# Projection and attention in one stage, with the scores made a second time keys first and normalised by a row of logarithms

### What is the reference?

```python
def axial_gqa_attention(h, w_qkv, q_gain, k_gain, w_o):
    qkv = h @ w_qkv                       # 512 x 1024 @ 1024 x 1536
    q, k, v = ...                         # 16, 4 and 4 heads of 64
    q = rmsnorm(q, q_gain)
    k = rmsnorm(k, k_gain)
    q = apply_axial_rope(q, cos, sin) * (HEAD_DIM ** -0.5)
    k = apply_axial_rope(k, cos, sin)
    scores = jnp.einsum('bkgqd,bksd->bkgqs', q_blk, kt)
    p = jax.nn.softmax(scores, axis=-1)
    o = jnp.einsum('bkgqs,bksd->bkgqd', p, vt)
    return o @ w_o
```

### Which lines change?

The stages "qkv" and "attn" become one. The keys and values are projected first, then the two chunks of queries; the last chunk is projected for tile 3 inside the first turn of the attention loop, and half of the heads' queries are normalised and rotated there too. Rotated queries and keys are split into a high and a low part (ScalarE rounds, GpSimd subtracts). A query tile is stacked as high and low part in the two halves of the partitions, the keys are held twice as high and as low part, and the scores are two fp32r matmuls. Their exponentials are used only for the sum. The same scores are then made again with keys along the partitions, again with two fp32r matmuls; the second has two more rows of contraction that add the least (negated) score and the logarithm of the sum of each query, which come there through a transpose and small DMAs between SBUF tiles. The exponential of that is the softmax in the layout which the matmul with the values needs, so the division, the 256 transposes and the copies of them are gone. Both slots of the output projection's first weights are split in this stage. The diff is cut; the parts left out are mostly the removed lines of the two stages above and the normalisation and rotation of the rows, regrouped by pairs of tiles.

```diff
     scale = float(A_DIM) ** -0.5
+    GROUP = A_HEADS // A_KV
+    LAST = A_HEADS + 3
...
-        def sb(name, shape, dtype=F32):
-            return ctx.enter_context(nc.sbuf_tensor("a_" + name, shape, dtype))
-
         o_region(nc, ctx, m, "a")
-        rot = sb("rot", [P, TT, 24, A_DIM])
-        v_tok = sb("v_tok", [P, TT, A_KV, 2, A_DIM])
-        q_t = sb("q_t", [P, 8, T])
-        k_t = sb("k_t", [P, A_KV, T])
-
-        with Stage(nc, "qkv") as S:
+        with Stage(nc, "attn") as S:
             ring = Ring(S, m, early)
...
+            rot = nc.alloc_sbuf_tensor_at("attn_rot", [P, 2, A_HEADS // 2, TT, 2, A_DIM], F32R, offset=m.o_at)
+            q_s = S.sb("q_s", [P, 4, T], F32R)
+            k_s = S.sb("k_s", [P, A_KV, T], F32R)
+            k_l = S.sb("k_l", [P, A_KV, T], F32R)
+            v_tok = S.sb("v_tok", [P, TT, A_KV, 2, A_DIM])
...
+            k_rot = nc.alloc_sbuf_tensor_at("attn_k_rot", [P, TT, A_KV, 4, A_DIM], F32R, offset=k_at)
+            raw = S.sb("raw", [P, TT, T])
+            q_c = S.sb("q_c", [P, 4, T], F32R)
...
+            def row_bank(c, t):
+                return m.bank[(t, 4 + t, t % 2)[c]]
...
+                out_early.load(sp, S, 3)
+                for h in range(A_HEADS):
+                    slot, loaded = h % 4, S.sem(f"q_c{h % 4}")
+                    sp.wait_ge(S.sem("q_moved"), h + 1)
+                    if h >= 4:
+                        sp.wait_ge(S.sem("scores_t"), TT * (h - 3))
+                    sp.dma_start(q_c[0:A_DIM, slot, :].bitcast(F32), q_s[0:A_DIM, h % 4, :].bitcast(F32)).then_inc(loaded, 16)
+                    sp.wait_ge(S.sem("c_lo"), h + 1)
+                    for part in range(2):
+                        sp.dma_start(q_c[A_DIM + part:A_DIM + part + 1, slot, :].bitcast(F32),
+                                     c_rows[0:TT, h % 2, part, :].bitcast(F32))\
+                            .then_inc(loaded, 16)
...
+                def rows(c, t, slot, first=0):
+                    bank = row_bank(c, t)
+                    for k4 in range(first, 4):
+                        k = 4 * slot + k4
+                        tokens, w = slice(t * P, (t + 1) * P), slice(k4 * T, (k4 + 1) * T)
+                        last = product3(nc, bank[:, :], m.h_hi[:, k, tokens], m.h_lo[:, k, tokens], ring.hi[:, slot, w],
+                                        ring.lo[:, slot, w], start=(k == 0), stop=(k == KD - 1))
+                    last.then_inc(S.sem(f"rows{slot}"), 1)
...
+                weights_of(1, 1)
+                for t in range(TT):
+                    rows(1, t, 1)
+                    if t == 1:
+                        pe.wait_ge(S.sem("row_lo"), TT)
+                        pe.wait_ge(S.sem("v_out"), TT)
+                        for kv in range(A_KV):
+                            for tt in range(TT):
+                                src = k_rot[:, tt, kv, 0:2, :].rearrange("p two d -> p (two d)")
+                                last = nc.tensor.matmul(m.bank[kv][:, tt * P:(tt + 1) * P], src, ident[:, :],
+                                                        start=True, stop=True)
+                            last.then_inc(S.sem("k_turned"), 1)
+                for kv in range(A_KV):
+                    pe.wait_ge(S.sem("k_moved"), kv + 1)
+                    for tt in range(TT):
+                        src = k_rot[:, tt, kv, 2:4, :].rearrange("p two d -> p (two d)")
+                        last = nc.tensor.matmul(m.bank[kv][:, tt * P:(tt + 1) * P], src, ident[:, :],
+                                                start=True, stop=True)
+                    last.then_inc(S.sem("k_turned"), 1)
+                weights_of(2, 0)
+                for t in range(2):
+                    pe.wait_ge(S.sem("k_moved"), A_KV + t + 1)
+                    rows(2, t, 0)
+                weights_of(2, 1)
+                for t in range(2):
+                    rows(2, t, 1)
+                pe.wait_ge(S.sem("raw_out"), 1)
+                rows(2, 2, 0)
+                rows(2, 2, 1)
...
+                def turn(h):
+                    pe.wait_ge(S.sem("row_lo"), TT * 2 if h < 8 else TT * 3)
+                    pe.wait_ge(S.sem("k_moved"), 2 * A_KV)
+                    if h >= 1:
+                        pe.wait_ge(S.sem("q_moved"), h)
+                    for t in range(TT):
+                        src = rot[:, h % 2, h // 2, t, :, :].rearrange("p two d -> p (two d)")
+                        last = nc.tensor.matmul(m.bank[2][:, t * P:(t + 1) * P], src, ident[:, :], start=True, stop=True)
+                    last.then_inc(S.sem("turned"), 1)
+                def scores(h, t):
+                    u, tokens = TT * h + t, slice(t * P, (t + 1) * P)
+                    pe.wait_ge(S.sem("q_moved"), h + 1)
+                    if u >= 2:
+                        pe.wait_ge(S.sem("summed"), u - 1)
+                    bank = m.bank[4 + u % 2]
+                    nc.tensor.matmul(bank[:, :], q_s[:, h % 4, tokens], k_s[:, h // GROUP, :], start=True, stop=False)
+                    nc.tensor.matmul(bank[:, :], q_s[:, h % 4, tokens], k_l[:, h // GROUP, :], start=False, stop=True)\
+                        .then_inc(S.sem("scores"), 1)
+                def turn_c(h):
+                    pe.wait_ge(S.sem("c_made"), h + 1)
+                    if h >= 1:
+                        pe.wait_ge(S.sem("c_lo"), h)
+                    nc.tensor.transpose(m.bank[3][0:TT, 0:P], c_col[:, TT * h:TT * h + TT], m.ident[:, :])\
+                        .then_inc(S.sem("c_turned"), 1)
+                def scores_t(h, st):
+                    v, keys = TT * h + st, slice(st * P, (st + 1) * P)
+                    if v < 2:
+                        pe.wait_ge(S.sem("k_copied"), 2)
+                        pe.wait_ge(S.sem("raw_out"), v + 3)
                     else:
-                        pe.wait_ge(S.sem("row_out"), 12)
-                    for j in range(4):
-                        src = rot[:, t, 8 * part + 2 * j:8 * part + 2 * j + 2, :].rearrange("p a d -> p (a d)")
-                        last = nc.tensor.transpose(m.bank[n % 4][:, j * P:(j + 1) * P], src, m.ident[:, :])
-                    last.then_inc(S.sem("turned"), 1)
+                        pe.wait_ge(S.sem("prob_made"), v - 1)
+                    bank = m.bank[v % 2]
+                    nc.tensor.matmul(bank[:, :], k_s[:, h // GROUP, keys], q_s[:, h % 4, :], start=True, stop=False)
+                    pe.wait_ge(S.sem(f"q_c{h % 4}"), 48 * (h // 4 + 1))
+                    nc.tensor.matmul(bank[:, :], k_c[0:A_DIM + 2, h // GROUP, keys], q_c[0:A_DIM + 2, h % 4, :],
+                                     start=False, stop=True).then_inc(S.sem("scores_t"), 1)
+                def weigh(h, st):
+                    if st == 0 and h >= 2:
+                        pe.wait_ge(S.sem("o_lo"), h - 1)
+                    pe.wait_ge(S.sem("prob_made"), TT * h + st + 1)
+                    nc.tensor.matmul(m.bank[6 + h % 2][:, :],
+                                     v_tok[:, st, h // GROUP, :, :].rearrange("p two d -> p (two d)"),
+                                     p_t[:, h % 2, st, :], start=(st == 0), stop=(st == TT - 1))\
+                        .then_inc(S.sem("weighed"), 1)
...
+                for i in range(LAST):
+                    if i + 1 < A_HEADS:
+                        turn(i + 1)
+                    for half in range(2):
+                        pair = (2 * half, 2 * half + 1)
+                        if 0 <= i - 2 < A_HEADS:
+                            for st in pair:
+                                scores_t(i - 2, st)
+                        if i < A_HEADS:
+                            for t in pair:
+                                scores(i, t)
+                        if i == 0:
+                            if half == 0:
+                                pe.wait_ge(S.sem("raw_out"), 2)
+                            rows(2, 3, half)
+                        if half == 0 and 0 <= i - 1 < A_HEADS:
+                            turn_c(i - 1)
+                        h = i - 3 if half == 0 else i - 2
+                        if 0 <= h < A_HEADS:
+                            for st in (2, 3) if half == 0 else (0, 1):
+                                weigh(h, st)
...
+                def row_roots(b):
+                    heads = 4 if b < 2 else 8
+                    act.wait_ge(S.sem("row_mean"), b + 1)
+                    nc.scalar.activation(stat[:, 2, :, 0:heads], stat[:, 1, :, 0:heads], ACT.Ln, bias=m.eps[:, 0:1])\
+                        .then_inc(S.sem("row_log"), 1)
+                    act.wait_ge(S.sem("row_log"), b + 1)
+                    nc.scalar.activation(stat[:, 3, :, 0:heads], stat[:, 2, :, 0:heads], ACT.Exp, scale=-0.5)\
+                        .then_inc(S.sem("row_root"), 1)
...
+                nc.scalar.preload_act_table_set("natural_log_exp_and_others")
...
+                def summed(h, t):
+                    u = TT * h + t
```

(191 more changed lines are left out.)

275 lines of the change are left out of this document (93 added, 182 removed).

### What does the profiler show before the change?

One profiled execution on the slowest core, in us unless ns is written; L12 is line 12 of the kernel. 1 busy time (PEld: TensorE's weight loads), 2 busy tenths in 40 slices (PEclk: granted clock), 3 DMA queues, 4 the chain that ended last, 5 costly groups with the idle time before them and its releaser, 6 DMA issues. The chain is left out here.

```text
span 4071.0 us, 46725 instructions
## 1 busy us (share of the span) xinstructions
PE 3904.8 (96%) x18344; PEld 3106.8 (76%) x18344; DVE 2245.6 (55%) x3068; ACT 1419.0 (35%) x1794; POOL 4.5 (0%) x13
## 2 busy tenths in 40 slices
PE   8999998999999999999899999979989999989998
PEld 6888853988888888784598888843777888877886
DVE  4435756555334443675666434577746763447763
ACT  4322421443322332341233332234344542334541
POOL 0000000000000000000000000000000000000000
PEclk9999999999999999999999999989999999999999
DMA  3222210003222222221001222200222222322222
GB/s 128 93 92 101 93 63 0 1 22 114 93 91 96 102 93 92 101 73 52 1 1 63 103 93 89 102 21 1 93 91 96 93 87 88 106 92 86 100 88 77
DMA packets 51509, 312.53 MB, mean 77 GB/s; under 512 B 6190, under 2 KB 6896, under 8 KB 23348
## 3 DMA queue, kind: packets, MB, share of 16 engines
q1 hardware_dynamic: 51380, 310.77, 22.1%
HBM read 308.65 MB, written 2.10 MB: 76 GB/s over the span
## 5 line engine op out<-in xcount | busy, mean ns | idle before, releaser
L145 PE MATMUL bank<-hidden_hi,w_hi 128*128 128x512 f32 x2688 | 1051.2, 391 | 23.7 <-DVE w_lo L181 12.9
L146 PE MATMUL bank<-hidden_lo,w_hi 128*128 128x512 f32 x2688 | 1047.3, 390 | 0.0
L147 PE MATMUL bank<-hidden_hi,w_lo 128*128 128x512 f32 x2688 | 1047.3, 390 | 0.0
L274 DVE TENSOR_TENSOR w_lo<-w_raw,w_hi 128x2048 fp32r<-128x2048 f32 (+1 forms) x277 | 570.6, 2060 | 389.8 <-ACT w_hi L269 382.4
L269 ACT ACTIVATE w_hi<-w_raw 128x2048 fp32r<-128x2048 f32 (+1 forms) x274 | 471.5, 1721 | 572.5 <-PE bank L147 525.9
L145 PEld LDWEIGHTS bank<-hidden_hi,w_hi 128*128 128x128 f32 x2688 | 505.4, 188 | 142.4 <-DVEq L261 14.9
L147 PEld LDWEIGHTS bank<-hidden_hi,w_lo 128*128 128x128 f32 x2688 | 505.5, 188 | 105.2
L146 PEld LDWEIGHTS bank<-hidden_lo,w_hi 128*128 128x128 f32 x2688 | 505.6, 188 | 104.5 <-issue 0.2
L145 PE MATMUL bank<-ffn_act_hi,w_hi 128*128 128x512 f32 x704 | 273.9, 389 | 0.0
L146 PE MATMUL bank<-ffn_act_lo,w_hi 128*128 128x512 f32 x704 | 273.9, 389 | 0.0
L147 PE MATMUL bank<-ffn_act_hi,w_lo 128*128 128x512 f32 x704 | 273.9, 389 | 0.0
(11 more groups left out here) (427 smaller groups left out, 5484.7 us busy)
## 6 DMA issues: line engine op xcount, KB each, us to landing
w_raw<-in_w_gu SPq DMA_DIRECT2D x132, 1024.0 KB, 4.8
w_raw<-in_w_down SPq DMA_DIRECT2D x96, 704.0 KB, 4.0
w_raw<-in_w_in SPq DMA_DIRECT2D x28, 1024.0 KB, 4.8
w_raw<-in_w_xattn SPq DMA_DIRECT2D x24, 1024.0 KB, 4.9
w_raw<-in_w_out SPq DMA_DIRECT2D x8, 1024.0 KB, 5.8
w_raw<-in_w_xattn_o SPq DMA_DIRECT2D x8, 1024.0 KB, 5.1
hyena_dft<-in_c_dft SPq DMA_DIRECT2D x6, 1024.0 KB, 10.0
w_raw<-in_w_qkv SPq DMA_DIRECT2D x6, 1024.0 KB, 4.8
```

The costliest lines, as they stand in the source:

```text
L145: nc.tensor.matmul(out, w_hi, x_hi, start=start, stop=False)
L146: nc.tensor.matmul(out, w_hi, x_lo, start=False, stop=False)
L147: return nc.tensor.matmul(out, w_lo, x_hi, start=False, stop=stop)
L274: nc.vector.tensor_tensor(self.lo[:, slot, 0:width], self.raw[:, slot, 0:width], self.hi[:, slot, 0:width].bitcast(F32), ALU.subtract)\
```

### How fast was the old version?

| | before |
|---|---|
| time, median of 3 runs | 4073.16 us (4072.24 to 4076.13) |
| the profiled execution, its own time | 4072.73 us |
| its span | 4071.0 us |
| granted TensorE clock, mean over the span | 0.983 |
| PE busy (TensorE matmuls) | 3904.8 us, 96% |
| DVE busy (VectorE) | 2245.6 us, 55% |
| ACT busy (ScalarE) | 1419.0 us, 35% |
| POOL busy (GpSimd) | 4.5 us |

### Did it help?

The kernel now needs 1.2% less time.

The kernel after takes 4029.93 us (median of 4 runs, 4027.7 to 4030.32), the kernel before 4073.94 us (4 runs, 4072.24 to 4076.13). The ratio is 0.988, with a 95% interval of 0.9864 to 0.9897. The profiled execution of after took 4029.81 us, its span is 4028.0 us against 4071.0.

The account below looks back on a forecast made before the run. ScalarE and VectorE together, no longer TensorE, were to set the loop at 8.5 us a head. Pieces of 38, 12, 20, 17, 119 and 14 made 220 us instead of 264; 2 more gave 46 off 4073: 4028, 8 in 10 4010 to 4052.

Parts of the forecast that it names:

- The forecast of the sum: Attention window, 264 us before: pieces 38, 12, 20, 17, 119 and 14 us make 220 us.
- the first turning of queries: Front of the attention: two projection chunks 38 us, turning of keys 12, most of the last chunk and turning 20.
- the first two turns: Start of the attention loop: its first two turns take 17 us.
- the next fourteen: Attention loop: fourteen full turns take 119 us, at 8.5 us a head.
- the tail: End of the attention, in which two heads are finished: 14 us.
- turning the keys with its waits: Front of the attention, after the first two projection chunks: turning of the keys with waits takes 12 us.
- the 24 early products: Start of the projection: products ahead of the 38 us counted for the first two projection chunks.
- who sets the loop: Attention loop: ScalarE and VectorE together set 8.5 us a head, no longer TensorE with its 7.6.
- the exponentials: ScalarE in the loop: two of 0.69 us and a read of 0.19, 1.57 a tile, 6.3 a head.
- A wait of ScalarE for a minimum: Loop: ScalarE waits about 1 us for VectorE, which lists two 0.69 us output copies ahead of the third minimum.
- 2 us from the second weight slot: Output projection's first weights: splitting the second slot ahead gives 2 us more, beyond the attention's 220 instead of 264.
- The way to a slower kernel: Loop: sums-to-rows path and exponential/logarithm changes exposed, 16 times 7 us, about 4139 us; slower by over 0.2%: 0.04.

### Why was the prediction right, and where it was not?

**The main cause.** TensorE set the old attention loop and sets the new one, and its time per head fell from 10.0 to 7.72 us. The larger part is the form of the first scores: one float32 matmul became two fp32r ones of stacked halves. Put into the old loop alone, this form made a head 8.44 us, which is all of the 0.39 us a tile that it takes off TensorE; taken out of the new loop alone, it put the head back to 9.97 us, and the kernel to 4067.0 us against 4029.9. So making the scores a second time, keys first, in place of the division and the transposes gained 0.72 us a head with fp32r scores (8.44 to 7.72) and next to nothing with float32 ones (10.0 to 9.97). What is not won in the loop is won in the front of the attention, where TensorE waited 17.0 us for the rotated rows and no longer does.

**Where 50 us come from.** The attention is 266.7 us before and 216.4 after. A kernel with the new loop, but with the last rows finished ahead of it, took 229.6. So running the loop over that row work is worth 13.2 us. The other 37.1 lie between before and that kernel: its loop, from the first matmul to the next stage, is 25.6 us shorter (161.1 to 135.5), and its front 11.5 (105.6 to 94.1). The front has the keys first and the rows regrouped by pairs; no run parts the two.

**The forecast of the sum was right, and the total in part by luck.** It had 220 us for the new attention instead of 264, and 4028 us in all; measured were 217, and 4029.9. By its own first and last matmuls the attention fell from 266.7 to 216.4 us, 50 us and not 44, and about 7 us were lost outside it, where the forecast had 2 us to gain: two errors that nearly offset each other. Its pieces were 70 us to the first turning of queries (70.8 measured), 17 for the first two turns (16.8), 119 for the next fourteen (114.0) and 14 for the tail (15.3). The first and the third agreement are in part luck. The fourteen turns were priced at 8.5 us each; the steady ones took 7.72, fourteen of which are 108 us, and the other 6 us went to the early turns, where TensorE waits for VectorE and is granted the half clock for a while. For the first piece the forecast allowed 12 us for turning the keys with its waits, of which the trace has 3.8 us of matmuls and about 2 of waits, and it left out of its sum the 24 early products, 5.4 us, and the half clock in the front (6.8 us, a cost of 3.4).

**The step that failed: who sets the loop.** The forecast took 7.6 us a head on TensorE, and then 8.5 because ScalarE and VectorE together would be slower. The trace has 7.72 us, with TensorE never idle in a steady turn, and ScalarE busy for 5.7 us of one and waiting for the rest. With one fp32r matmul of each tile left out a head took 6.80 us and the kernel 4020.1: all four matmuls of a head came back as time in the steady turns, which cannot be if another engine sets the pace. The terms that were mis-sized are the exponentials. The forecast priced both with the 0.69 us of the old one, which has a bias and an accumulated sum, and added 0.19 for the read of the sum: 1.57 us a tile. Two plain ones end 1.09 us after the first began, 0.55 each, and two with a sum begin 0.68 us apart, the read included (2754.41 and 2755.09 us of the timeline): 1.23 us a tile, 1.4 us a head less. A wait of ScalarE for a minimum, about 1 us, was booked as time of the loop, though it fell inside TensorE's 3.86 us for two tiles. And even with it the named terms do not make 8.5: 6.3, about 1, the logarithm (0.21 measured) and the copy of the row (0.25) are 7.8.

**The step that had no base: 2 us from the second weight slot.** The forecast took 2 us off for splitting it in this stage. Before as after, TensorE has one gap of 1.7 to 1.8 us ahead of the output projection, and then runs on: 88 matmuls in the first 20 us in both traces. Nothing was gained there: TensorE had not waited for that split before either.

**The term that was missing: the clock behind the attention.** The same 5262 matmuls behind it took 1202.4 us before and 1208.4 after. In seven kernels with this same code the length, less half of the time at the half clock, lies between 1177.2 and 1178.1 us (in an eighth, with 1.8 us of matmuls more, it is 1178.5). So in the two profiled executions 6 us of the 50 went back through the granted clock, and most of the 1.4 us in front of the attention too. How much of it belongs to the change is less sure: the mean granted clock is 0.981 or 0.982 in all four executions of after, and it is 0.983 in the profiled one of before, but 0.981 to 0.983 in 22 of its 27 executions and 0.978 or 0.979 in five. Why after has four short dips in the second hundred microseconds behind the attention and before only one is not settled. With eight matmuls more ahead of that stretch one dip went away, but the dips in front of the attention, in code that nobody changed, differ from trace to trace as well.

**The way to a slower kernel did not come.** The forecast's other side was a row of logarithms exposed at each head, and ScalarE changing its tables between exponential and logarithm. From the start of the attention to the next stage there are two table loads of 1.3 us, at 2611 and 2614 us, both ahead of the loop, and in the loop, with its exponentials and logarithms, there is none; the transfers for the rows are issued 2.4 to 3.7 us before the matmul that reads them in the turn that was read; TensorE's weight loads wait 0.6 us for them in all.

**Why the parts do not add up.** The fp32r form in the old loop, alone, made the kernel only 10 us faster (4065.7 against 4075.7), though each steady tile was 0.39 us shorter. At the start of the loop TensorE ran out of work for 1.1 us, and the granted clock was 0.50 for 31 us from within this gap on, some 15 us of cost. With 12 of 64 tiles left in the slower float32 form the start was dense again, the clock 1.00, and the kernel 4057.0 us (before, run beside it: 4073.1). The mean clock of the whole kernel was 0.977 to 0.979 in all ten executions of the first and 0.981 or 0.982 in all five of the second. But before itself came down to 0.978 or 0.979 in five of its 27 executions, so such a loss can come without this edit; where the clock fell in those five is not on record. The Trainium skill, in "TensorE: Matmul & The Clock Gate", section "HAM oscillation — how this bites in real kernels", tells of a kernel in which TensorE waits for a transfer after every short block of matmuls, and each wait brings the half clock back. The trace agrees in that the half clock came back with a wait, but the waits here are shorter than the ones it tells of: idle 17 us for the rows, then 8 us of work, 1.3 us idle between the stages, 2 us of work, and 1.1 us idle. (Before has the first two waits too, and not the third.) It differs in that the clock then stayed half for 31 us with TensorE busy in 25.00 of 25 us of the window from 2713 to 2738. In the new kernel the projection of the last tile fills the loop's first turn, and the half clock in the attention is 20.5 us in all, against 30.7 before and 61.4 with the fp32r form alone.

### What carries over to other kernels?

Price each engine's turn with rows of the very form that the new code uses, and then take the largest sum; a wait inside the longest engine's turn is not time. Where TensorE is the limit, first ask in which form a product is made: two fp32r matmuls over stacked high and low halves took 0.47 us here where one float32 took 0.86 to 0.95. Making TensorE faster at the start of a stage can cost much of the saving in clock (with the fp32r scores in the old loop about 15 of 25 us), so put independent matmuls (here part of a projection) where the pipeline is still filling, and look at the granted clock behind the change, too.

### What did the runs show of the hardware that was not expected?

GpSimd's operations hold up some of VectorE's. Both pairs are from after's timeline (VectorE, then GpSimd):

```profile
2667.24 1.83 DVE L1103 TENSOR_TENSOR rb<-sq,attn_table 128x512 f32<-128x512 f32 x1
...
2686.28 1.12 DVE L1154 TENSOR_TENSOR attn_c_col<-attn_logs,attn_least 128x4 f32<-128x4 f32 x1
```
```profile
2667.22 1.29 POOL L1036 TENSOR_TENSOR attn_rot<-attn_r,attn_rot 128x512 fp32r<-128x512 f32 x1 [4.66 <-ACT attn_rot L924]
...
2685.48 1.90 POOL L1027 CAST attn_k_c<-attn_k_l 64x2048 fp32r<-64x2048 f32 x1
```

The subtraction of 128x4 takes 0.15 us at the median of its 16 times, and 1.12 us here, where it ends 0.02 us after the cast; TensorE waits 2.5 us for it and for what stood before it. The 128x512 product takes 0.69 us elsewhere and 1.83 us here: it began 0.02 us after GpSimd's operation and ends 0.56 us after the end of that, as if it had done most of its own 0.69 us only then. The Trainium skill, in "SBUF — State Buffer", section "SBUF: two separate sides", says that the two engines share a pair of ports which one of them holds for a whole instruction; a VectorE operation with two inputs in SBUF takes part in this only against a GpSimd operation that reads SBUF. The trace agrees: both of these VectorE operations have two inputs in SBUF, and both GpSimd operations read it. GpSimd's memset of 1.80 us at 2683.6, which reads nothing, held none of the three VectorE operations with two inputs in SBUF that began beside it (0.42, 0.42 and 0.69 us, as elsewhere); VectorE's 64x512 subtraction with one input in the PSUM took its usual 0.69 us beside a GpSimd subtraction at 2734.0. It goes the other way too: two 128x512 subtractions of GpSimd that begin at 2657.92, 1.3 us each elsewhere, took 4.65 us together, and VectorE's 2.28 us subtraction of 128x2048 with two inputs in SBUF began 0.02 us before the second. That the port is the reason was not tried by a run.

The half clock lasted long after TensorE was busy again: 31 us in the profiled execution of the old loop with fp32r scores. All ten executions of this kernel have a mean granted clock of 0.977 to 0.979, against 0.981 or 0.982 in the five with float32 in the first 12 tiles.
